# Feed forward: when the first half's tiles are normed, and where the shared tiles start

### Which function is being tuned?

```python
# end of the first block, f32
n2 = rmsnorm(h1, norm2_g)                       # EPS = 1e-6
h  = h1 + (silu(n2 @ w_gate) * (n2 @ w_up)) @ w_down     # D_FF = 2816
x  = rmsnorm(h, final_norm_g)                   # (16 meta tokens are cut off before)
# begin of the second block
h  = layer_norm(x, ln_in_g, ln_in_b)            # LN_EPS = 1e-5
...                                             # projections, band attention, gated
...                                             # linear attention, output block
```

### Which lines change?

The norm of the first half leaves the turn. At J = 22 each tile of `ff_acc` is stored raw as soon as its last addition is done, and `ff_acc` is loaded for the second half. From J = 24 to 31 one raw tile a step is read back into the scratch ring `z` (which the turn used for the transposed tiles), normed by ScalarE, VectorE and GpSimd, and stored. The first three tiles of the second half are fetched at J = 19 and scaled behind the additions of J = 21, where before they were fetched two steps later and scaled at the turn. `rs2` moves from the left end of SBUF to the right end and is padded, and `shift` is doubled, which moves the start of every tile: the shared tiles at the right now start at a multiple of 128 bytes.

```diff
--- before.py
+++ after.py
@@ -170,7 +170,7 @@
     ctx = ExitStack()
     with ctx:
         c = Core(nc, ctx, t)
-        c.rs2 = c.sb(ctx, "rs2", [P, NT])
+        c.rs2 = c.sb(ctx, "rs2", [P, nc.sbuf_top % P // 4], side="right")[:, 0:NT]
         c.h1 = c.scratch("h1", [TOK, D])
         c.h2 = c.scratch("h2", [TOK, D])
         c.u_meta = c.scratch("u_meta", [META, W5])
@@ -1279,7 +1279,7 @@
         self.st6 = c.sb(stack, "st6", [P, HT, 12])
         self.mv = c.sb(stack, "mv", [P, HT, 2])
         self.rl = c.sb(stack, "rl", [P, HT])
-        self.shift = c.sb(stack, "shift", [P, HT])
+        self.shift = c.sb(stack, "shift", [P, 2 * HT])
         self.h2v = by_time(c.h2[:, :])
 
     def events(self):
@@ -1381,10 +1381,12 @@
 
         g2_in, rows_in, gu_in, down_in = c.loads(4)
         h1_in, acc_in = c.loads(3), c.loads(HT)
-        n_high, gu_high, d_high, silu, f_high = c.events("act", 5)
+        raw_st, raw_in, h2_st = c.loads(HT), c.loads(3), c.loads(3)
+        n_high, gu_high, d_high, silu, f_high, h_sq, h_root, h_n = c.events("act", 8)
         scaled, n_low, gu_low, d_low, mult, f_low, added = c.events("dve", 7)
+        h_gf, h_st, h_mv, h_eps, h_var, h_rl, h_shift, h_b = c.events("dve", 8)
+        h_g, = c.events("pool", 1)
         z_turned, gu_mm, down_mm = c.events("pe", 3)
-        leave.events()
         first = [c.across("sp") for _ in range(5)]
 
         def nth(half, i):
@@ -1425,8 +1427,24 @@
 
             def load_acc(half, i):
                 if half:
-                    e.wait_ge(*leave.h2_st[i](1))
+                    e.wait_ge(*raw_st[i](1))
                 e.dma_start(acc[:, i, :], h1v[half, i]).then_inc(*acc_in[i].up())
+
+            def store_raw(i):
+
+                e.wait_ge(*added(8 * (NJ - 1) + i + 1))
+                e.dma_start(h1v[0, i], acc[:, i, :]).then_inc(*raw_st[i].up())
+
+            def load_raw(i):
+                if i == 0:
+                    e.wait_ge(*z_turned(24))
+                if i >= 3:
+                    e.wait_ge(*h2_st[i % 3](i // 3))
+                e.dma_start(z[:, i % 3, :], h1v[0, i]).then_inc(*raw_in[i % 3].up())
+
+            def store_normed(i):
+                e.wait_ge(*h_b(i + 1))
+                e.dma_start(leave.h2v[0, i], z[:, i % 3, :]).then_inc(*h2_st[i % 3].up())
 
             load_gate_up(1)
             load_down(0)
@@ -1440,19 +1458,23 @@
                     load_down(J)
                 if J + 2 <= LAST:
                     load_gate_up(J + 2)
-                if J == NJ - 1:
+                if J == NJ - 3:
                     for i in range(3):
                         fetch(i)
                 if J == NJ:
-                    for i in range(3, HT):
-                        fetch(i)
-                if J in (NJ, NJ + 1):
-                    leave.store(e, 0, J - NJ)
-                    for i in range(4 * (J - NJ), 4 * (J - NJ) + 4):
+                    for i in range(HT):
+                        if i + 3 < HT:
+                            fetch(i + 3)
+                        store_raw(i)
+                    for i in range(HT):
                         load_acc(1, i)
-                if J == NJ + 4:
-                    e.wait_ge(*leave.h2_st[0](1))
-                    e.wait_ge(*z_turned(24))
+                if 0 <= J - NJ - 3 < HT:
+                    store_normed(J - NJ - 3)
+                if 0 <= J - NJ - 1 < HT:
+                    load_raw(J - NJ - 1)
+                if J == NJ + 3 + HT:
+                    for x in range(3):
+                        e.wait_ge(*h2_st[x]((HT - x + 2) // 3))
                     e.dma_start(z[:, 2, :], c.h2[0:P, :]).then_inc(*first[4].up())
                     for piece in (2, 3):
                         e.dma_start(z[:, piece - 2, :].rearrange("p (k c) -> p k c", k=2),
@@ -1465,10 +1487,24 @@
                 e.wait_ge(*acc_in[i](2))
 
         def gpsimd(e):
-            leave.gpsimd(e, 0)
-            leave.gpsimd(e, 1)
+            for i in range(HT):
+                e.wait_ge(*h_n(i + 1))
+                e.tensor_tensor(z[:, i % 3, :], z[:, i % 3, :], leave.lg[:, :], ALU.mult).then_inc(
+                    *h_g.up())
 
         def scalar(e):
+            def norm(i):
+                tile, ss = z[:, i % 3, :], leave.ss[:, i:i + 1]
+                e.wait_ge(*raw_in[i % 3](i // 3 + 1))
+                if i:
+                    e.wait_ge(*h_sq(i))
+                e.activation(leave.junk[:, :], tile, ACT.Square, accum_out=ss).then_inc(*h_sq.up())
+                e.wait_ge(*h_var(i + 1))
+                e.activation(ss, ss, ACT.Sqrt).then_inc(*h_root.up())
+                e.wait_ge(*h_shift(i + 1))
+                e.activation(tile, tile, ACT.Identity, scale=leave.rl[:, i:i + 1],
+                             bias=leave.shift[:, i:i + 1]).then_inc(*h_n.up())
+
             def turn(half, i):
                 for g in range(2):
                     e.wait_ge(*z_turned(2 * nth(half, i) + g + 1))
@@ -1516,8 +1552,8 @@
                 if J == NJ:
                     for i in range(HT):
                         turn(1, i)
-                if J in (NJ, NJ + 1):
-                    leave.scalar(e, J - NJ, lambda i: added(8 * (NJ - 1) + i + 1))
+                if 0 <= J - NJ - 2 < HT:
+                    norm(J - NJ - 2)
                 if J <= LAST:
                     gate_up(J, 0)
                     gate_up(J, 1)
@@ -1567,6 +1603,35 @@
                 e.wait_ge(*down_mm(8 * J + m + 1))
                 both = acc[:, m, :].rearrange("p (a b) -> p a b", a=2)
                 e.tensor_tensor(both, both, banks[pair][:, :, :], ALU.add).then_inc(*added.up())
+
+            def norm(i):
+                tile, ss, rl = z[:, i % 3, :], leave.ss[:, i:i + 1], leave.rl[:, i:i + 1]
+                mean, var = leave.mv[:, i, 0:1], leave.mv[:, i, 1:2]
+                if i == 0:
+                    e.wait_ge(*rows_in(3))
+                e.wait_ge(*h_sq(i + 1))
+                e.tensor_tensor(tile, tile, leave.gf[:, :], ALU.mult).then_inc(*h_gf.up())
+                e.wait_ge(*h_gf(i + 1))
+                for h in range(2):
+                    e.bn_stats(leave.st6[:, i, 6 * h:6 * h + 6],
+                               tile[:, h * W5:(h + 1) * W5]).then_inc(*h_st.up())
+                e.wait_ge(*h_st(2 * i + 2))
+                e.bn_aggr(leave.mv[:, i, :], leave.st6[:, i, :]).then_inc(*h_mv.up())
+                e.tensor_scalar(ss, ss, LN_EPS / D, LN_EPS * EPS, ALU.mult, ALU.add).then_inc(
+                    *h_eps.up())
+                e.wait_ge(*h_eps(i + 1))
+                e.wait_ge(*h_mv(i + 1))
+                e.tensor_tensor(ss, ss, var, ALU.add).then_inc(*h_var.up())
+                e.wait_ge(*h_root(i + 1))
+                e.reciprocal(rl, ss).then_inc(*h_rl.up())
+                e.wait_ge(*h_rl(i + 1))
+                e.scalar_tensor_tensor(leave.shift[:, i:i + 1], mean, -1.0, rl, ALU.mult,
+                                       ALU.mult).then_inc(*h_shift.up())
+
+            def shift_out(i):
+                e.wait_ge(*h_g(i + 1))
+                e.tensor_tensor(z[:, i % 3, :], z[:, i % 3, :], leave.lb[:, :], ALU.add).then_inc(
+                    *h_b.up())
 
             split_first(0)
             turn(0, 4)
@@ -1580,24 +1645,24 @@
                 if J + 1 <= LAST:
                     split_gate_up(J + 1)
                 if J == NJ:
-                    scale(0)
                     for m in range(HT):
-                        if m + 1 < HT:
+                        if 3 <= m + 1 < HT:
                             scale(m + 1)
                         turn(1, m)
                         add(J - 1, m)
-                if J in (NJ, NJ + 1):
-                    leave.vector(e, J - NJ, rows_in)
+                if 0 <= J - NJ - 2 < HT:
+                    norm(J - NJ - 2)
                 if J <= LAST:
                     gate_up(J, 0)
-                    if J == NJ + 1:
-                        leave.shift_out(e, 1)
                     gate_up(J, 1)
-                    if J == NJ:
-                        leave.shift_out(e, 0)
+                if 0 <= J - NJ - 2 < HT:
+                    shift_out(J - NJ - 2)
                 if J >= 1 and J != NJ:
                     for m in range(HT):
                         add(J - 1, m)
+                if J == NJ - 1:
+                    for i in range(3):
+                        scale(i)
 
         def pair_of(J, m):
```

### Where does the old version spend its time?

One profiled execution on the slowest core, in us unless ns is written; L12 is line 12 of the kernel. 1 busy time (PEld: TensorE's weight loads), 2 busy tenths in 40 slices (PEclk: granted clock), 3 DMA queues, 4 the chain that ended last, 5 costly groups with the idle time before them and its releaser, 6 DMA issues. The chain is left out here.

```text
span 3739.9 us, 42878 instructions
## 1 busy us (share of the span) xinstructions
PE 3513.4 (94%) x17364; PEld 2823.2 (75%) x17364; DVE 1718.3 (46%) x2514; ACT 1102.9 (29%) x1860; POOL 506.8 (14%) x618
## 2 busy tenths in 40 slices
PE   9968699999999988999999989999998899999998
PEld 7855387888888876888888877777666688877776
DVE  3255555444444457444444444232133377753333
ACT  4222523211111124111111133333233366632222
POOL 3516000000000002000000003111101066311211
PEclk9989799999999999999999999999998999999999
DMA  3110132411111133111111124343232534341120
GB/s 98 46 40 3 65 123 102 130 51 51 51 51 36 50 96 124 53 49 51 51 51 40 34 97 147 111 133 108 77 118 90 144 89 116 88 164 56 55 74 23
DMA packets 211757, 293.11 MB, mean 78 GB/s; under 512 B 20840, under 2 KB 151424, under 8 KB 209512
## 3 DMA queue, kind: packets, MB, share of 16 engines
q1 hardware_dynamic: 200232, 254.29, 22.5%
q0 software_dynamic: 8480, 27.43, 1.9%
q10 hardware_dynamic: 2848, 8.64, 0.6%
HBM read 226.72 MB, written 66.25 MB: 78 GB/s over the span
## 5 line engine op out<-in xcount | busy, mean ns | idle before, releaser
L134 PE MATMUL bank<-n_rounded,gate_up_lo 128*128 128x512 f32 x1408 | 555.4, 394 | 0.0
L136 PE MATMUL bank<-n_rounded,gate_up_hi 128*128 128x512 f32 x1408 | 555.1, 394 | 0.0
L135 PE MATMUL bank<-n_rounded,gate_up_hi 128*128 128x512 f32 x1408 | 555.1, 394 | 0.0
L1569 DVE TENSOR_TENSOR ff_acc<-ff_acc,bank 128x1024 f32<-128x1024 f32 x352 | 418.7, 1219 | 31.0 <-PE bank L136 7.3
L1557 DVE TENSOR_TENSOR quarter<-quarter,bank 128x512 f32<-128x512 f32 x88 | 60.6, 689 | 638.5 <-PE bank L136 625.3
L136 PEld LDWEIGHTS bank<-n_rounded,gate_up_hi 128*128 128x128 f32 x1408 | 263.5, 187 | 65.2
L134 PEld LDWEIGHTS bank<-n_rounded,gate_up_lo 128*128 128x128 f32 x1408 | 263.7, 187 | 64.9
L135 PEld LDWEIGHTS bank<-n_rounded,gate_up_hi 128*128 128x128 f32 x1408 | 263.6, 187 | 64.8
L134 PE MATMUL bank<-down_hi,ff_lo 128*128 128x512 f32 x704 | 278.2, 395 | 15.8 <-DVE ff_acc L1569 8.5
L135 PE MATMUL bank<-down_lo,ff_hi 128*128 128x512 f32 x704 | 277.0, 393 | 0.0
L136 PE MATMUL bank<-down_hi,ff_hi 128*128 128x512 f32 x704 | 276.4, 393 | 0.0
(11 more groups left out here) (361 smaller groups left out, 7155.9 us busy)
## 6 DMA issues: line engine op xcount, KB each, us to landing
pw_stage<-in_w_in SPq DMA_DIRECT2D x52, 512.0 KB, 4.6
quarter<-in_w_gate SPq DMA_DIRECT2D x44, 512.0 KB, 4.1
quarter<-in_w_up SPq DMA_DIRECT2D x44, 512.0 KB, 5.4
quarter<-in_w_down SPq DMA_DIRECT2D x44, 512.0 KB, 3.5
quarter<-h SPq DMA_DIRECT2D x33, 512.0 KB, 3.9
x_ring<-in_x SPq DMA_DIRECT2D x16, 512.0 KB, 3.6
x_res<-in_x SPq DMA_DIRECT2D x16, 512.0 KB, 3.7
h<-x_res ACTq DMA_DIRECT2D x16, 512.0 KB, 2.6
```

The source lines that it names most:

```text
L134: e.matmul(out, lhs[1], rhs[0], start=first, stop=False)
L135: e.matmul(out, lhs[0], rhs[1], start=False, stop=False)
L136: return e.matmul(out, lhs[0], rhs[0], start=False, stop=last)
L1569: e.tensor_tensor(both, both, banks[pair][:, :, :], ALU.add).then_inc(*added.up())
```

### How fast was the old version?

| what | value |
|---|---|
| median of 3 runs | 3760.46 us |
| the profiled execution's own time | 3741.59 us |
| its span | 3739.9 us |
| TensorE busy | 3513.4 us (94%) |
| VectorE busy | 1718.3 us (46%) |
| ScalarE busy | 1102.9 us (29%) |
| GpSimd busy | 506.8 us (14%) |
| granted TensorE clock, mean | 0.974 |
| TensorE idle for VectorE, 1375 to 1560 us | 25.2 us |

### What was predicted before the run?

TensorE never waits in the steady part; VectorE's chain sets the pace at the turn. 16.5 + 3 - 3, about 17 us, and a small part of the open 33 us give 3740 us from 3760, range 3692 to 3762.

### What happened to the run time?

Run time stayed within half a per cent, down by 0.39%.

The changed kernel takes 3737.78 us (median of 20 runs, 3728.45 to 3756.36), the kernel before 3749.68 us (20 runs, 3738.39 to 3769.84): a ratio of 0.9961, 95% interval 0.9944 to 0.9977. By this interval the change is 8 to 21 us faster, 14.6 us in the middle; the medians alone are 11.9 us apart.

A forecast was written before the change was run, and what follows sets the result against it.

The forecast's parts named there:

- The main cause: Step across the turn of the halves: 49.8 us against a steady 33.3; the 16.5 us lost come back nearly in full.
- The three scalings ahead: At the turn: of 11.9 us of waits for scaled tiles, 3 us come back, the scalings staying on VectorE's chain.
- The norm in the steps: Eight steps that now hold one tile's norm each: a cost of 0.4 us a step, 3 us.
- the late silu: In those eight steps: the norm's work and two table loads push silu some 6 us later, with 5 to 6 us of room.
- one more addition on VectorE ahead of the eight: In those eight steps: an added VectorE instruction, counted with silu's delay in the 0.4 us a step.
- The places: Matmuls reading shared places (394 ns against 389): if start address is why, another 33 us; a little less likely than not.

### Why was the prediction right, and where two of its terms were wrong?

**The main cause.** Before, the norm of the finished tiles, four at a time, stood on ScalarE and VectorE ahead of silu(gate) * up and of the additions. TensorE ran into both in the step behind the turn of the halves: it waited 4.8 us for the product and 8.5 us for an accumulator tile, and ran a while at the lower clock behind them. The order of VectorE in that step shows it (timeline, kernel before): the last part of the norm, four additions of `row_lin_b`, runs ahead of the second product and of the additions that free the accumulator tiles:

```profile
1463.06 0.69 DVE L1557 TENSOR_TENSOR quarter<-quarter,bank 128x512 f32<-128x512 f32 x1 [6.62 <-ACT quarter L1498]
...
1465.27 6.78 DVE L1348 TENSOR_TENSOR ff_acc<-ff_acc,row_lin_b 128x1024 f32<-128x1024 f32 x4
1471.97 0.67 DVE L1557 TENSOR_TENSOR quarter<-quarter,bank 128x512 f32<-128x512 f32 x1
...
1473.95 3.48 DVE L1569 TENSOR_TENSOR ff_acc<-ff_acc,bank 128x1024 f32<-128x1024 f32 x3
```

The first product, at 1463.06 us, waited 6.6 us for ScalarE, which normalised the four tiles ahead of silu. With raw tiles stored and the norm taken one tile a step later, that step fell from 49.8 to 32.0 us, with no wait of TensorE left. With this move alone, and the three scalings left where they were, turn and next step together took 89.3 us against 107.2 us before: 17.9 us less. Over all steps of the second half it was 12.4 us less, since the eight steps with a norm cost 5.6 us, and the kernel took 3736.41 us (ratio 0.9973, interval 0.9953 to 0.9993). With the early scalings alone it took 3748.60 us (ratio 0.9994, interval 0.9965 to 1.0023), with the new places alone 3749.96 us (ratio 1.0015, interval 0.9994 to 1.0036). The prediction read this cause from the waits and the length of the steps and put it at 16.5 us; that step became 17.8 us shorter.

**The sum.** The prediction forecast a gain of 16.5 us for the norm and 3 us for the scalings, less 3 us for the steps that now hold the norm, about 17 us, and 3740 us as the time. Measured were 17.2 us less at the turn and 5.6 us more in the eight steps with a norm, 11.7 us in all in the traces, and 3737.78 against 3749.68 us in the runs. That the time came out 2 us from the forecast is partly luck: the sum was subtracted from 3760 us, the median of three runs, while twenty runs have 3749.68 us. As a gain, 20 us were named for the time and 14.6 us (8 to 21) are measured. The lower end of the range, 3692 us, is 18 us below what the terms give when all of them come true (3760 - 17 - 33 = 3710 us).

**The three scalings ahead: 3 us forecast, a loss of 0.7 us measured.** Turn and next step took 89.3 us with the scalings left at the turn and 90.0 us with them ahead. This term failed. The prediction saw that VectorE's chain of additions, scalings and splits sets the pace of the turn, and still counted 3 us, for which it gives no working. It overlooked what VectorE would then wait for. VectorE reached the scaling of the fourth tile earlier, but that tile's load was issued only behind three weight loads, which wait for VectorE's own splits. It went out 8.2 us into the turn, where it was 7.5 us before (1386.32 behind 1378.85 us), and VectorE waited 2.8 us for it. With the early scaling put into the kernel before, which has no raw stores, the wait was still 2.9 us and the turn 58.1 us, so bandwidth taken by the stores is not the cause. With that one load issued ahead of the weights the turn fell from 58.0 to 55.9 us. The three scalings also stand ahead of the split of the down weights, for which TensorE now waits 2.4 us. The turn's length follows VectorE's chain. From the start of the turn (the mark of ScalarE) to its last addition there VectorE stood idle for 2.6 us when the scalings were left at the turn and for 3.5 us with the scalings ahead, and the addition came 0.8 us later; with the load issued first it was idle for 1.2 us, and turn and next step together were 1.45 us shorter than with the scalings left at the turn (87.89 against 89.34 us). So even without the late load the scalings ahead gave only half of the 3 us.

**The norm in the steps: 0.4 us a step forecast, 0.7 us measured.** The prediction gave two reasons, the late silu and one more addition on VectorE ahead of the eight. The second was right and its size was off. The last addition of the norm puts the eight additions of the step 1.1 us later, and TensorE's fourth down product waits. The profile shows 0.41 us of idle time, but the starts of the matmuls on both sides are 0.80 us apart where 0.23 is usual (timeline of TensorE, changed kernel):

```profile
1549.52 0.39 PE L135 MATMUL bank<-down_lo,ff_hi 128*128 128x512 f32 x1
1549.75 0.39 PE L136 MATMUL bank<-down_hi,ff_hi 128*128 128x512 f32 x1
1550.55 0.50 PE L134 MATMUL bank<-down_hi,ff_lo 128*128 128x512 f32 x1 [0.41 <-DVE ff_acc L1605]
1550.89 0.40 PE L135 MATMUL bank<-down_lo,ff_hi 128*128 128x512 f32 x1
```

The wait breaks the overlap of one matmul with the next: 0.57 us there and 0.11 us behind it (0.34 instead of 0.23) make the 0.7 us. With the addition put behind the eight, all steps took 33.3 us, as without a norm. The late silu cost nothing: silu starts 10.4 us into such a step (1535.12 behind the mark at 1524.71 us) where it was 4.6 us before (1490.65 behind 1486.08 us), VectorE waits 3.2 us for it, and TensorE does not. (A table load, of which the norm adds two a step, takes 1.28 us in the trace, and the next activation starts 1.29 us after it began. The Trainium skill, page "ScalarE: Activation LUTs", section "What ACT_TABLE_LOAD costs", counts 2.66 us for a switch, 1.28 us of load and 1.38 us of drain. The load agrees; the drain is not in the trace, where the activation ahead of the load ends at 1533.82 us and the one behind it starts at 1535.12 us, 1.30 us later.)

**The places: up to 33 us held open, nothing measured.** The prediction asked whether the start address of the shared tiles makes the 5 ns by which matmuls that read them (394 ns) take longer than those that read a tile of the left side (389 ns). The two figures were read rightly, but this start address is not their reason: with the shared tiles at a multiple of 128 bytes the mean was 395 ns, the others stayed at 389 ns, and a step took 33.29 us against 33.30 us. (The 6,500 matmuls of the prediction stand there without a row; the three groups that read `n_rounded` have 4,224.) What the 5 ns come from stays open.

### What carries over to other kernels?

A chain of small dependent work belongs into steps in which the engines that do it have time left beside TensorE, in pieces smaller than that time, and inside a step behind whatever feeds TensorE next: a single 1.1 us instruction ahead of the additions cost 0.7 us in each of eight steps. When work moves ahead on an engine, look up when its next input load is issued: here it stood in the program behind three loads that waited for the same engine, and went out only after them. Look at the idle time of the engine that sets the pace, not at the waits of the one that follows it: here TensorE's waits in the turn fell from 11.7 to 10.8 us while VectorE's idle time rose from 2.6 to 3.5 us, and the turn became 0.7 us longer. When executions of a kernel differ by as much as a change is worth, measure the lengths of the steps that the change touches, not the spans.

### What was not expected of the hardware?

Executions of one program differ by up to 31 us (3738.39 to 3769.84 us) without a different instruction in them. The two profiled executions, before and after, show where such a difference can come from, in their case 21.5 us: the feed forward's first weight split starts at 650.77 us in the profiled execution before and at 672.31 us in that of the changed kernel, although the stages ahead of it are the same but for the places. The stretch of 200 to 300 us shows it (start and end; busy us and count of PE, PEld, DVE, ACT, POOL; granted clock, DMA share, GB/s), in the kernel before:

```profile
200.00:300.00 100.00, 68.28 (x342) 49.48 (x341) 60.30 (x89) 22.28 (x38) 27.92 (x36) 0.83 0.12 38
```

and in the changed kernel:

```profile
200.00:300.00 100.00, 70.68 (x294) 49.18 (x293) 54.93 (x77) 18.86 (x30) 22.48 (x29) 0.69 0.12 37
```

The granted clock is 0.69 instead of 0.83 there, and 0.82 instead of 0.95 in the 100 us after. The waits of TensorE up to the feed forward add up to 91.5 and 91.2 us, so they are not the difference. That the places are not the cause is seen in the kernel with the norm's addition put behind: it has the new places too, a clock of 0.81 there, and its feed forward starts at 652.46 us. So the span after is the span before, plus 21.5 us of clock, minus 11.7 us of the change: 3739.9 + 9.8 = 3749.7 us, and 3749.6 us is what it was.

Something like it happens on a small scale. Behind the wait of 8.5 us TensorE comes back at a granted clock of 0.50 (1475.2 to 1481.0 us), which is 1.2 GHz: the matmuls start 0.427 us apart, and for how many of them differs with no change in the work. In the kernel before the faster rhythm begins at 1480.93 us, 5.7 us after the wait's end:

```profile
1475.21 0.80 PE L134 MATMUL bank<-down_hi,ff_lo 128*128 128x512 f32 x1 [8.53 <-DVE ff_acc L1569]
...
1480.93 0.41 PE L135 MATMUL bank<-down_lo,ff_hi 128*128 128x512 f32 x1
```

With the new places alone it begins after 3.0 us. 2.7 us less at half the clock are 1.35 us of work, and that step was 1.4 us shorter (48.43 against 49.79 us):

```profile
1486.51 0.79 PE L134 MATMUL bank<-down_hi,ff_lo 128*128 128x512 f32 x1 [8.49 <-DVE ff_acc L1569]
...
1489.54 0.39 PE L135 MATMUL bank<-down_lo,ff_hi 128*128 128x512 f32 x1
```

The Trainium skill, page "TensorE: Matmul & The Clock Gate", section "Wait — 56ns, not 53.3ns?", gives 426.7 ns from start to start for 512 columns at the lower clock, and the trace agrees. It gives 215.7 ns at the full clock; the trace shows 227 to 233 ns in this kernel.
